# Moving the shared SBUF region of a two-block transformer kernel by 416 bytes, to a multiple of 2048 bytes from the weights

### What is the reference?

```python
# first block
h = rms_norm(x, norm_mix)
p = h @ w_in                       # then token shift, split into branches
out_a = rwkv7_branch(...)          # recurrence with a state per head
out_b = short_conv_branch(cb, cc, cx, conv_w)
merged = (sigmoid(ga + bg_a) * (out_a @ w_proj_a)
          + sigmoid(gb + bg_b) * (out_b @ w_proj_b))
x = x + merged @ w_out_mix
x = x + memory_cross_attention(rms_norm(x, norm_xattn), mem_n, w_q, w_kv, w_xo)
x = x + square(relu(rms_norm(x, norm_mlp) @ w_up)) @ w_down
x = rms_norm(x, norm_final)
# second block
proj = _rms(x, norm_gain) @ w_in_2
o_a = _gated_delta_rule(...)       # recurrence by chunks of 64
o_b = _stick_breaking(...)         # attention by blocks of 128
merged = gates_a * (o_a @ w_up_a) + gates_b * (o_b @ w_up_b)
return x + merged @ w_out
```

### What does the change do?

The shared region's first byte was the next free one behind the constants, 142048. It is now rounded up so that its distance from `w_hi` (and so from `x_t`, `h_hi`, `h_lo` and `w_raw`, whose sizes are multiples of 2048) is a multiple of 2048 bytes: 142464. Everything placed with `at` moves up by 416 bytes, the same in every partition; buffers placed from `w_base` or `h_base` stay.

```diff
     c.half_decay, c.half_beta = (sb(n, [P, CHUNKS, DN_HEADS // 2]) for n in ("half_decay", "half_beta"))
-    c.aux_base = nc.sbuf_base
+    c.aux_base = c.w_base + (nc.sbuf_base - c.w_base + 2047) // 2048 * 2048
     c.ps = ctx.enter_context(nc.psum_tensor("ps", [P, 8, HALF], F32))
```

### What does the profiler show before the change?

One profiled execution on the slowest core, in us unless ns is written; L12 is line 12 of the kernel. 1 busy time (PEld: TensorE's weight loads), 2 busy tenths in 40 slices (PEclk: granted clock), 3 DMA queues, 4 the chain that ended last, 5 costly groups with the idle time before them and its releaser, 6 DMA issues. The chain is left out here.

```text
span 3048.4 us, 48151 instructions
## 1 busy us (share of the span) xinstructions
PE 2913.2 (96%) x20106; PEld 2301.5 (75%) x20106; DVE 1474.8 (48%) x1683; ACT 910.3 (30%) x1368; POOL 1098.1 (36%) x749
## 2 busy tenths in 40 slices
PE   7999888999999999999999999999999899989999
PEld 6776777778878766777888887777887677866677
DVE  6554443324475343643333333777578433357561
ACT  5433222321011023422222222424233332357400
POOL 1331213444345421334444444311211453435552
PEclk9999999999999999999999999999999999999999
DMA  6243333432051211011111111122233534321143
GB/s 210 80 135 114 90 97 82 134 116 75 21 166 42 69 32 45 28 42 56 56 56 49 50 47 49 36 63 83 84 104 96 166 105 131 110 87 63 59 139 124
DMA packets 308554, 258.30 MB, mean 85 GB/s; under 512 B 46754, under 2 KB 269145, under 8 KB 308362
## 3 DMA queue, kind: packets, MB, share of 16 engines
q1 hardware_dynamic: 308106, 255.47, 27.6%
q10 hardware_dynamic: 256, 0.07, 0.0%
HBM read 191.79 MB, written 63.31 MB: 84 GB/s over the span
## 5 line engine op out<-in xcount | busy, mean ns | idle before, releaser
L280 PE MATMUL ps<-h_hi,w_hi 128*128 128x512 f32 x1584 | 511.6, 404 | 5.8 <-POOL w_lo L177 3.7
L280 PE MATMUL ps<-h_lo,w_hi 128*128 128x512 f32 x1584 | 490.0, 391 | 0.0
L280 PE MATMUL ps<-h_hi,w_lo 128*128 128x512 f32 x1584 | 489.1, 390 | 0.0
L161 POOL TENSOR_TENSOR w_hi<-w_raw,ones 128x1024 fp32r<-128x1024 f32 x90 | 220.8, 2453 | 573.4 <-PE ps L280 395.7
L280 PEld LDWEIGHTS ps<-h_hi,w_hi 128*128 128x128 f32 x1584 | 296.1, 188 | 96.7 <-issue 34.4
L280 PEld LDWEIGHTS ps<-h_lo,w_hi 128*128 128x128 f32 x1584 | 298.4, 188 | 63.5
L280 PEld LDWEIGHTS ps<-h_hi,w_lo 128*128 128x128 f32 x1584 | 298.1, 188 | 63.0
L793 POOL TENSOR_TENSOR op_lo<-w_raw,op_hi 128x512 fp32r<-128x512 f32 x128 | 166.2, 1300 | 279.9 <-ACT op_hi L782 278.6
L164 POOL TENSOR_TENSOR w_lo<-w_raw,w_hi 128x1024 fp32r<-128x1024 f32 x90 | 233.4, 2593 | 7.1
L1300 DVE TENSOR_TENSOR x_t<-x_t,ps 128x512 f32<-128x512 f32 x128 | 88.0, 689 | 232.9 <-PE ps L832 215.8
L177 POOL TENSOR_TENSOR w_lo<-w_raw,w_hi 128x1024 fp32r<-128x1024 f32 x30 | 73.1, 2438 | 303.6 <-ACT w_hi L172 303.6
(11 more groups left out here) (571 smaller groups left out, 5556.6 us busy)
## 6 DMA issues: line engine op xcount, KB each, us to landing
w_raw<-in_w_in_dram SPq DMA_DIRECT2D x91, 512.0 KB, 4.9
w_raw<-in_w_up_dram SPq DMA_DIRECT2D x32, 512.0 KB, 4.1
w_raw<-in_w_down_dram SPq DMA_DIRECT2D x32, 512.0 KB, 3.4
kv_raw<-in_w_kv_dram SPq DMA_DIRECT2D x16, 512.0 KB, 6.0
mix_gates<-mix_sig SPq DMA_DIRECT2D x16, 512.0 KB, 3.0
mix_gate_b<-mix_gates SPq DMA_DIRECT2D x32, 256.0 KB, 4.0
mix_gates<-w_raw SPq DMA_DIRECT2D x16, 512.0 KB, 2.8
x_in<-in_x_dram SPq DMA_DIRECT2D x8, 512.0 KB, 8.8
```

The costliest lines, as they stand in the source:

```text
L161: pool.tensor_tensor(c.w_hi[:, s], c.w_raw[:, s], c.ones[:].unsqueeze(1).broadcast_to([P, KT, P]), ALU.mult).then_inc(c.w_rounded, 1)
L280: last = pe.matmul(o, w[:, s, k], a[:, k - offset, (half + h) * width:(half + h + 1) * width], start=(k == kts[0] and w is c.w_hi and a is ...
```

### How fast was the old version?

| | |
|---|---|
| median of 3 runs | 3047.97 us (3045.13 to 3050.85) |
| the profiled execution's own time | 3050.4 us |
| span of its trace | 3048.4 us |
| TensorE matmul busy | 2913.2 us, 96% |
| TensorE weight load busy | 2301.5 us, 75% |
| VectorE busy | 1474.8 us, 48% |
| GpSimd busy | 1098.1 us, 36% |
| ScalarE busy | 910.3 us, 30% |
| moved by DMA | 258.30 MB, 85 GB/s |
| mean granted TensorE clock | 0.987 |

### What was expected?

The prediction took TensorE to bound the kernel where the moved region is used. Matmuls and other engines gave 0 us each, the waits no gain: 3048 + 0 = 3048 us, stated as 3047 us, no change, range 3037 to 3058 us.

### Did it help?

Change in run time: -0.8%.

The changed kernel took 3023.48 us (median of 4 runs, 3021.66 to 3026.10) against 3046.55 us for the kernel before in the same comparison: a ratio of 0.992, with a 95% interval of 0.9908 to 0.9932. The forecast was 3047 us and no change.

A forecast was written before the change was run, and what follows sets the result against it.

The forecast's parts named there:

- TensorE bounds the kernel where the region is used, so the change must act on the matmuls or the waits between them: Projection and MLP stretches: TensorE busy all of the time and 99.88 of 100 us, so only matmuls or waits could matter.
- The present offset costs the stream nothing, so nothing comes back there; 0 us: Matmuls in projection (unmoved buffers) and MLP (half moved): 427 against 429 in 100 us, so no gain, 0 us.
- VectorE's additions don't depend on the distance; 0 us: VectorE additions: 1216 ns with both inputs moved, 1218 with one; a third's 3414 put down to another engine's traffic; 0 us.
- The waits stay: TensorE's waits of 6.9, 6.8 and 7.4 us (scan, attention, keys and values): even a tenth faster ahead, only some 2 us.
- Equal distances may put streams that are read at once onto the same part of the memory more often, 3061 us: Two engines' streams: TensorE's 135 us not busy might grow by a tenth, giving 3061 us; slower by over 0.2%: chance 0.16.

### Why was the prediction wrong, and what makes the kernel faster?

**The main cause.** In a steady stream a 128x512 float32r matmul starts 227 ns after the one before it where the buffers of the moving operand (the one streamed through TensorE) and of the stationary one (loaded ahead, here mostly the weights) lie a multiple of 256 bytes apart in the partition. Where they don't, it starts after 228 to 241 ns, with a mean of 233 ns. The trace shows the load of the next product's stationary operand beside each running matmul; that the two reads hinder each other is inferred from this, while the dependence on the distance is measured. Before, the region of branches and hidden units lay 30304 bytes from the weights, 96 bytes off a multiple of 256; the change made it 30720. The 3648 products that stream from that region past weights outside it went from 871.6 to 850.9 us from start to start, which is 20.6 us of the 25.9 us by which the span fell. The MLP's 768 products with the normalised input gave 2.9 us, and 288 of the last projection, which stream weights from the region past a stationary piece of the normalised input, 1.9 us. Moving the region up by another 32 bytes gave 3046.67 us, all of the gain lost; moving everything up by 32 bytes, so that the region has that same address but the distances are kept, gave 3020.83 us. With the weights put 32 bytes off the normalised input the slow products changed places: those with `h_hi` and `h_lo`, the two halves of the normalised input, went from 227 to between 231 and 235 ns, those with the hidden units stayed at 227, and the kernel took 3057.16 us.

**"TensorE bounds the kernel where the region is used, so the change must act on the matmuls or the waits between them": right.** Its busy time fell by 25.0 us, and the time with no matmul under way stayed at 135 us.

**"The present offset costs the stream nothing, so nothing comes back there; 0 us": this step failed, and it makes the miss.** It set 427 matmuls in 100 us of a projection with unmoved operands beside 429 in the MLP with moved ones, and read them as the same rate. But the projection's window was not all of one kind. It also held 16 products of squares and sums with `ones`, in full float32, which last 590 ns each and start 428 ns apart: some 7 us for 16. Without them it is 411 products in 93 us, 227 ns each. The lines view of that window of the kernel before shows them:

```profile
L280 PE MATMUL ps<-h_lo,w_hi 128*128 128x512 f32 x138 | 42.6, 390 | 0.0
...
L2351 PE MATMUL ps<-ro_sq,ones 128*128 128x512 f32 x8 | 4.1, 590 | 0.0
L2345 PE MATMUL ps<-ro_y,ones 128*128 128x512 f32 x8 | 4.1, 590 | 0.0
```

The next window, 700 to 800 us, held nothing but products with `h_hi` and `h_lo`: 443. Beside the MLP's 429 that says 226 against 233 ns, a loss of some 7 ns a product, or some 26 us for 3648 such products. That is near the 25.9 us of the whole, in part by luck: those products gave 20.6 us. The mean durations told it as well, more faintly: 394 to 400 ns for the hidden units' products, and 390 and 391 for two of the three with `h_hi` and `h_lo`. After the change the former are 390 and 391 too:

```profile
L832 PE MATMUL ps<-hid_hi,op_hi 128*128 128x512 f32 x448 | 175.0, 391 | 2.7 <-DVE x_t L1300 2.7
L832 PE MATMUL ps<-hid_hi,op_lo 128*128 128x512 f32 x448 | 175.0, 391 | 0.0
L832 PE MATMUL ps<-hid_lo,op_hi 128*128 128x512 f32 x448 | 174.8, 390 | 0.0
```

**"VectorE's additions don't depend on the distance; 0 us": right for these.** They took 1212, 3415 and 1214 ns in the median after the change, 1216, 3414 and 1218 before. That the 3414 ns are another engine's doing was not tried.

**"The waits stay": right.** TensorE's three groups behind work on the moved region were 6.9, 6.8 and 7.4 us and are 7.0, 7.4 and 7.3.

**"Equal distances may put streams that are read at once onto the same part of the memory more often, 3061 us": wrong in its direction.** It thought of streams of two engines that would lengthen TensorE's idle time, and gave the penalty to equal remainders. The runs give it to unequal ones, between two operands of TensorE itself, while the idle time stayed.

**What stays open.** Which of the two reads is held up, and by what. Remainders of 32, 96, 128 and 192 by 256 were all slow, at 3044 to 3047 us, and were not told apart further.

The MLP's 768 products of `h_hi` and `h_lo` with the weights gave 2.9 us though neither operand moved. In the kernel before, 29 of the 46 switches from the moved region back to `h_hi` are followed by these intervals in ns, to within 1 ns, and then by 226 or 227:

```
233 236 224 231 236 228 233 231
```

Another 15 are followed by six such intervals, 231 twice and then the last four. The same eight numbers stand in the kernel with all of SBUF 32 bytes higher, whose distances are all those of the changed kernel: in 14 places of its MLP they follow a wait of TensorE (intervals of 447, 306 and 229 ns). So the distance of the present operands isn't all that sets an interval. A stream that was disturbed, by products at a bad distance or by a wait, took up to eight more products to come back to 227 ns. By the intervals under 300 ns, this makes 1.6 of the 2.9 us. Why it takes so many products is open.

The Trainium skill's page "SBUF — State Buffer" (Specifications (TRN2)) gives SBUF lines of 16 bytes, with a penalty for each access that crosses to a new line. The starts of all these buffers were multiples of 32 in each kernel, slow or fast, so that no run here shows such a line at work.

### What carries over to other kernels?

Where products stream from one hand-placed buffer while the stationary operand is loaded from another, put the buffers a multiple of 256 bytes apart in the partition; here it cost 416 bytes and gave 0.8% of a kernel whose TensorE is 96% busy. It was measured for float32r products of 128x512 with a load for each. A busy share near 100% doesn't say that matmuls run at their rate: count them in windows that hold a single kind, one window for each pair of operands, and compare the time from start to start. Before two windows are called alike, look at what else is in them.

### What did the runs show of the hardware that was not expected?

- The distance between the moving and the stationary operand alone costs a 128x512 product 1 to 14 ns on top of 227 ns: 227 ns with the region 30464 and 30720 bytes from the weights, 228 to 241 ns at 30304, 30336, 30400 and 30752. The mean was 233 ns at each of the four.
- The absolute address plays no part that these runs can see: with all of SBUF 32 bytes higher the kernel took 3020.83 us, against 3023.48 us.
- The price is not spread evenly. At the old distance three successive products with the same hidden units took 231, 232 and 237 ns from start to start; with the region 30400 bytes from the weights all three took 233 or 234.
- A stream of TensorE that was disturbed went through up to eight intervals of 224 to 236 ns before it was back at 227: in the kernel before behind products at a bad distance, and in the kernel with all of SBUF 32 bytes higher behind a wait.
